# Two DMA queues for the expert weights: down from ScalarE, gate and up from SyncE

## What was changed

ScalarE asks for the down chunks in its loop, between the copy of hT and the copy of the result, in turn i those of block i. The waits on a slot's use are the same. The preload's one semaphore becomes three, one for each matrix, and the wait for it goes from SyncE's preload into the two loops, ahead of each matrix. The loads behind SyncE's loop are gone. Seven semaphores that had no use make room (not shown).

```diff
         for c in range(MOE_SLOTS):
             if c == MOE_SLOTS - 2:
                 sp.wait_ge(*mix.event("logits"))
-            moe_load(sp, m, W, c, 0).then_inc(mo.sem["mo_first"], 16)
-        sp.wait_ge(mo.sem["mo_first"], 16 * MOE_SLOTS)
+            moe_load(sp, m, W, c, 0).then_inc(mo.sem[f"mo_first{c // KD}"], 16)
         sp.wait_ge(*sg.event("bei"))
...
+def expert_loads(eng, sg, m, W, i, experts, fresh, chunks, back):
+
+    def free(c):
+        if c % KD == 0:
+            eng.wait_ge(sg.sem[f"mo_first{c // KD}"], 16 * KD)
+        return eng.wait_ge(*sg.event("used", c, loop=i, back=back))
+
+    e = eng.value_load(m[experts][0:1, bass.ds(i + 1 - back, 1)], min_val=0, max_val=EXPERTS - 1)
+    new = eng.value_load(m[fresh][0:1, bass.ds(i + 1 - back, 1)], min_val=0, max_val=1)
+    with eng.If(new == 1):
+        for c in chunks:
+            free(c)
+            moe_load(eng, m, W, c, e).then_inc(*sg.inc(f"mo_raw{c}", also=[("raw", c)], n=16))
+    with eng.If(new == 0):
+        for c in chunks:
+            free(c).then_inc(sg.sem[f"mo_raw{c}"], 16)
...
     with sp.Fori(0, count) as i:
-        loads(i, "bei", "fresh", range(0, DOWN_FROM))
-        loads(i, "bed", "freshd", range(DOWN_FROM, MOE_SLOTS))
...
+        expert_loads(sp, sg, m, W, i, "bei", "fresh", range(0, DOWN_FROM), 1)
...
     act.nop().then_inc(sg.sem["mo_y"], 32)
+    for c in range(DOWN_FROM, MOE_SLOTS):
+        act.nop().then_inc(sg.sem[f"mo_raw{c}"], 16)
     with act.Fori(0, count) as i:
...
         act.activation(m["hT"][:], b[6][:], ACT.Copy, scale=0.5).then_inc(*sg.inc("mo_act", also=[("hT", None)]))
 
+        expert_loads(act, sg, m, W, i, "bed", "freshd", range(DOWN_FROM, MOE_SLOTS), 0)
         act.wait_ge(*sg.event("y", loop=i))
```

More of the change, by code:

```diff
@@ L234 @@
     act_free dve_free act_out dve_out act_sq act_root act_hi dve_h dve_lo act_exp act_pt act_qk
-    pair_in0 pair_in1 pair_in2 pair_in3 dve_max dve_p dve_qa dve_pt dve_y dve_sum ada_out"""
+    dve_max dve_p dve_qa dve_pt dve_y dve_sum ada_out"""
+PAIR_SIGNALS = " pair_in0 pair_in1 pair_in2 pair_in3"
 PAIRS_BEFORE = {0: (0,), 2: (1, 2, 3)}
@@ L1318, in program @@
         for l in range(DEPTH):
-            sg = Signals(nc, ctx, LAYER_SIGNALS, at.setdefault(f"layer{l}", {}), f"_{l}")
+            sg = Signals(nc, ctx, LAYER_SIGNALS + ("" if l else PAIR_SIGNALS), at.setdefault(f"layer{l}", {}), f"_{l}")
             layers.append(Part(sg, l, layer_chunks(l), layers[-1] if l else None, "raw_used", "w_hi"))
@@ L1501 @@
 MIX_FIRST = mix_groups()
-MIX_SIGNALS = """mix_act mix_dve mix_pe mix_raw0 mix_raw1 mix_raw2 mix_raw3 mix_used mix_hi mix_gain mix_small mix_free_act
+MIX_SIGNALS = """mix_dve mix_pe mix_raw0 mix_raw1 mix_raw2 mix_raw3 mix_used mix_hi mix_gain mix_small mix_free_act
     mix_free_dve mix_out_act mix_out_dve mix_router mix_bias mix_split mix_terms"""
@@ L2140 @@
 UP_FROM, DOWN_FROM = KD, 2 * KD
-MOE_SIGNALS = "mo_gain mo_last mo_first mo_act mo_dve mo_pe mo_down mo_idx mo_x mo_y " + " ".join(f"mo_raw{c}" for c in range(MOE_SLOTS))
+MOE_SIGNALS = "mo_gain mo_last mo_first0 mo_first1 mo_first2 mo_act mo_dve mo_pe mo_down mo_idx mo_x mo_y " + " ".join(f"mo_raw{c}" for c in range(MOE_SLOTS))
 MOE_SEEDED = ("mo_act", "mo_dve", "mo_pe", "mo_down", "mo_x", "mo_y")
@@ L2402, in moe_load @@
     return sp.dma_start(m["ring"][:, c, :], w[:, MOE_CHUNKS[c][1], :])
-def moe_sp(sp, sg, m, W, count):
[L2407 to L2419, removed]
-    with sp.Fori(0, count) as i:
-        loads(i, "bei", "fresh", range(0, DOWN_FROM))
-        loads(i, "bed", "freshd", range(DOWN_FROM, MOE_SLOTS))
[L2426 to L2434, removed]
+def expert_loads(eng, sg, m, W, i, experts, fresh, chunks, back):
[12 more added lines that the diff above has]
+            free(c).then_inc(sg.sem[f"mo_raw{c}"], 16)
+def moe_sp(sp, sg, m, W, count):
+    with sp.Fori(0, count) as i:
+        expert_loads(sp, sg, m, W, i, "bei", "fresh", range(0, DOWN_FROM), 1)
     sp.wait_ge(sg.sem["mo_y"], count * 32 + 64)
```

## What the kernel has to compute

```python
def expert_block(args):
    xb, e = args
    gate = xb @ w_gate[e] + b_gate[e]
    up = xb @ w_up[e] + b_up[e]
    gate = jnp.minimum(gate, SWIGLU_LIMIT)
    up = jnp.clip(up, -SWIGLU_LIMIT, SWIGLU_LIMIT)
    glu = gate * jax.nn.sigmoid(SWIGLU_ALPHA * gate)
    return (glu * (up + 1.0)) @ w_down[e] + b_down[e]
```

## Where the time went without the edit

| | |
|---|---|
| median of three runs | 3004.77 us |
| profiled execution | 3001.55 us, span 2999.8 us |
| PE (TensorE) busy | 2815.4 us, 94% |
| DMA queue of SyncE (q1) | 590.80 MB |
| DMA queue of ScalarE (q10) | 15.47 MB |
| chain that ended last | PE 76%, DMA 7%, DVE 5%, SPq 5% |
| landing, median from the request | ring<-w_gate 10.8 us, ring<-w_up 13.8, ring<-w_down 14.6 |

### Profiler output for the unedited kernel

One profiled execution on the slowest core, in us unless ns is written; L12 is line 12 of the kernel. 1 busy time (PEld: TensorE's weight loads), 2 busy tenths in 40 slices (PEclk: granted clock), 3 DMA queues, 4 the chain that ended last, 5 costly groups with the idle time before them and its releaser, 6 DMA issues.

```text
span 2999.8 us, 38024 instructions
## 1 busy us (share of the span) xinstructions
PE 2815.4 (94%) x13136; PEld 1709.0 (57%) x13136; DVE 1229.9 (41%) x2117; ACT 743.8 (25%) x1068; POOL 112.6 (4%) x171
## 2 busy tenths in 40 slices
PE   7899999999999999999999969999999999999993
PEld 5686678888778677888877743333333332332221
DVE  5874767764673654333384431111111111111113
ACT  4734332222463334222233310000000000000001
POOL 0000000000000003000010000000000000000002
PEclk9999999999999999999999969999999999999997
DMA  8260345764323036242223084959889899999995
GB/s 271 78 206 29 100 135 163 227 183 120 99 84 85 15 85 191 84 112 77 87 77 97 2 321 156 406 200 402 325 318 408 315 409 410 410 410 410 410 410 192
DMA packets 399230, 638.69 MB, mean 213 GB/s; under 512 B 34640, under 2 KB 284624, under 8 KB 399136
## 3 DMA queue, kind: packets, MB, share of 16 engines
q1 hardware_dynamic: 381024, 590.80, 54.9%
q0 software_dynamic: 9376, 31.14, 3.0%
q10 hardware_dynamic: 8736, 15.47, 1.5%
HBM read 610.79 MB, written 26.54 MB: 212 GB/s over the span
## 4 chain that ended last, share of the span: by engine, by line
PE 76%; DMA 7%; DVE 5%; SPq 5%; ACT 4%; issue 2%; POOL 0%; ACTq 0%; DVEq 0%; another core or an unknown queue 0%
PE bank L2510 27%; PE bank L194 14%; PE bank L196 13%; PE bank L195 13%; DMA ring<-w_down 6%; SPq L2402 4%; PE bank L2515 1%; PE bank L1123 1%; PE bank L1082 1%; PE bank L2504 1%; PE bank L1083 1%; DVE WLO L167 1%; ACT WHI L157 1%; DMA pairs<-w_ada 1%; DVE x2t L2612 1%
## 5 line engine op out<-in xcount | busy, mean ns | idle before, releaser
L2510 PE MATMUL bank<-ring,xT 128*64 128x512 f32 x3200 | 716.1, 596 | 21.8 <-DMA ring<-w_up 8.9
L194 PE MATMUL bank<-HH,WHI 128*128 128x512 f32 x1344 | 542.9, 404 | 29.8 <-DVE WLO L167 12.1
L195 PE MATMUL bank<-HL,WHI 128*128 128x512 f32 x1344 | 530.0, 394 | 0.0
L196 PE MATMUL bank<-HH,WLO 128*128 128x512 f32 x1344 | 529.9, 394 | 0.0
L2510 PEld LDWEIGHTS bank<-ring,xT 128*64 128x64 f32 x3200 | 221.3, 137 | 463.4 <-issue 382.6
L2510 PE MATMUL bank<-ring,hT 128*64 128x512 f32 x1600 | 367.6, 597 | 16.6 <-DMA ring<-w_down 15.0
L167 DVE TENSOR_TENSOR WLO<-RAW,WHI 128x2048 fp32r<-128x2048 f32 (+1 forms) x132 | 281.4, 2133 | 107.8 <-ACT WHI L157 107.6
L194 PEld LDWEIGHTS bank<-HH,WHI 128*128 128x128 f32 x1344 | 257.0, 191 | 92.6 <-DVE WLO L167 17.7
L195 PEld LDWEIGHTS bank<-HL,WHI 128*128 128x128 f32 x1344 | 256.8, 191 | 55.0 <-issue 2.9
L196 PEld LDWEIGHTS bank<-HH,WLO 128*128 128x128 f32 x1344 | 256.4, 191 | 55.4
L2475 DVE TENSOR_SCALAR gc<-bank 128x512 f32<-128x512 f32 x50 | 34.6, 691 | 601.2 <-PE bank L2510 583.6
(11 more groups left out here) (439 smaller groups left out, 2798.2 us busy)
## 6 DMA issues: line engine op xcount, KB each, us to landing
ring<-w_gate SPq DMA_DIRECT2D x256, 512.0 KB, 10.8
ring<-w_up SPq DMA_DIRECT2D x256, 512.0 KB, 13.8
ring<-w_down SPq DMA_DIRECT2D x256, 512.0 KB, 14.6
RAW<-w_ffn_in SPq DMA_DIRECT2D x88, 512.0 KB, 5.3
RAW<-w_ada SPq DMA_DIRECT2D x40, 1024.0 KB, 5.3
RAW<-w_in SPq DMA_DIRECT2D x37, 1024.0 KB, 6.2
RAW<-w_ffn_out SPq DMA_DIRECT2D x32, 704.0 KB, 4.8
expert_results<-ysb ACTq DMA_DIRECT2D x102, 128.0 KB, 5.5
```

What stands on the lines that cost most here:

```text
L194: pe.matmul(out, lhi, rhi, start=start, stop=False)
L195: pe.matmul(out, lhi, rlo, start=False, stop=False)
L196: return pe.matmul(out, llo, rhi, start=False, stop=stop)
L2510: ins = pe.matmul(out[halves(h), :], xT[:, k % 4, halves(k // 4)], m["ring"][:, c, h * 512:(h + 1) * 512], start=False, stop=k == KD - 1)
```

## On the chip

The kernel now needs 1.9% more time.

The change made the kernel slower: 3058.07 us (median of four runs, 3054.89 to 3062.06) against 3002.85 us of the kernel before, timed beside it. The ratio is 1.0191, with a 95% interval from 1.0176 to 1.0205 (the two medians divided give 1.0184); the medians stand 55 us apart.

The account below looks back on a forecast made before the run. The prediction took TensorE to bound the expert loop from 1800 us and the transfers (410 GB/s) late on. Its terms, -6.6 + 15 + 6.9, gave about +15 us and a forecast of 3018 us, range 2994 to 3034.

Parts of the forecast that it names:

- the wait at the loop's start, -6.6 us: Start of expert loop: TensorE's 6.6 us wait for SyncE, until all 24 preloaded chunks land, should go with separate waits.
- nothing lost while TensorE bounds the loop: Expert loop from 1800 us: TensorE is the limit and the DMA engines have room, so no cost was counted.
- +15: Whole kernel: the predicted net change in us, summed from -6.6, +15 and +6.9.
- 3 us of idle DMA in each of five late repeats, 15 us: From 2400 us on: nothing outstanding when the last up chunk lands; 3 us idle in about five repeats, 15 us.
- 6.9 us more at the end, where the last down products come behind the transfers instead of beside them: Last repeat of the expert loop: 6.9 us of down products follow the transfers instead of running beside them.
- the queues don't share evenly, 2998 us: Expert loop: uneven sharing keeps the old arrival order, only the start's gain counts, 2998 us; chance of faster 0.28.

## Afterwards

### Why the direction was right and the size wrong

A stall here is TensorE's wait for weights, and a repeat runs from the end of one stall on the critical chain to the end of the corresponding one behind it: four early ones (up to about 2440 us), where TensorE was thought to be the limit, and five late ones, where the transfers are.

**The main cause.** The down weights on a second queue share the DMA engines evenly with the gate and up weights that TensorE needs before them. With the change up chunks land 2.56 us apart, before it down chunks land 1.28 us apart, and both times the engines carry 410 GB/s; in one such wait (1911 to 1932 us) SyncE's queue moves 4.29 MB and ScalarE's 4.04. When the two queues hold the chunks in the order of need (each of the three matrices halved between them, and ScalarE asking for half as many bytes again), the expert loop takes 1194.3 us, against 1250.4 us with the change and 1187.7 us with all weights on SyncE and the same waits by matrix. So 56.1 of the 62.7 us that the second queue cost the loop come from the order, and not from ScalarE's requests or from two queues as such; by the median times it is 54.4 of 68.5 us (3058.07, 3003.65 and 2989.54 us). The Trainium skill, "DMA: Bandwidth & Descriptors", section "Queues, rings and completion order", says that each DMA engine takes turns between the queues that have work for it; the doubled spacing agrees.

**Forecast faster: the wait at the loop's start, -6.6 us.** Right. With the preload awaited matrix by matrix and nothing else changed, TensorE no longer waits there, and the kernel takes 2989.54 us, a ratio of 0.9958 to before (0.9941 to 0.9974). In its profiled execution the first stall ends 6.6 us sooner after the loop's start; over the whole loop 3.6 us are left, and where the median's remaining gain of 12.8 us lies is not shown.

**Forecast: nothing lost while TensorE bounds the loop.** This step failed, and it is the first reason why +15 became +55. The prediction read the early part as bound by TensorE, with room on the DMA engines, and gave it no cost. Over 150 us the engines are not full (281 GB/s), but where a block with new weights follows another, they are: from 1904 to 1932 us they carry 410 GB/s before and after. Before, TensorE is busy for all of these 28.00 us, and its own stall, which ends on a down chunk at 1950.40 us, holds only some 2 us of waits; with the change it is busy for 22.38 us, because half of the 410 GB/s is down weights that aren't needed yet. Four such repeats take 513.6 us with the change and 486.6 with all weights on SyncE and the same waits: 27.0 us. Of these, 19.5 us are idle time of TensorE; in the other 7.5 it is busy longer with the same 2310 matmuls (485.8 us, 478.3), at a granted clock of 0.98 and not 1.00, which falls while it waits. An average over a stretch hid a limit that lasts some 30 us, and the chain of the kernel before already ran through the transfer of a down chunk at 1933.99 us.

**Forecast: 3 us of idle DMA in each of five late repeats, 15 us.** Right in kind, mis-sized by more than two. The five repeats cost 36.8 us (523.2 against 486.4), and the transfers fall from 410 to 383 GB/s from 2400 to 2900 us. The five gaps miss 5.6 to 8.0 us of transfer time each, about 33 us in all; the two longest are those right behind which TensorE's granted clock is low (0.83 over 20 us, in the others 1.00). At one gap the last up chunk is there at 2865.43 us, ScalarE's first request for down comes at 2867.77, and full rate is back by 2874: 6.2 us of transfer time are missing. The estimate of 3 us took one chunk's products (0.9) and, with no row for it, a transfer's start (2.1). But the engines already slow down before the last chunk is there (182 GB/s from 2862 to 2866 us), TensorE first has to use a down chunk, and the engines climb back over some us. With four down chunks left on SyncE's queue, behind the up chunks, the mean is back at 403 GB/s, and the five late repeats cost 8.3 us and not 36.8.

**Forecast: 6.9 us more at the end, where the last down products come behind the transfers instead of beside them.** Not a term of its own. From the end of the last stall to the last product it is 40.8 us with the change (2968.16 to 3008.97) and 35.2 with all weights on SyncE (2917.69 to 2952.93), 5.6 us more; but the first stall ends 6.8 us earlier after the loop's start (172.8 us, 179.5 there), since it ends on up chunks. The repeats alone make up the loss: 27.0 + 36.8 = 63.8 us, and 63.8 + 5.6 - 6.8 gives the 62.7 to within rounding.

**The sum.** -6.6 + 15 + 6.9 = 15.3 us on the 3004.77 us then known gives 3020 us; the forecast names 3018.

**Forecast as the strongest way to be wrong: the queues don't share evenly, 2998 us.** It didn't happen: the chunk spacing doubles. Asking for down only once the next block's up chunks had landed didn't help either (3062.32 us): down chunks then land 2.57 us apart, beside gate and up chunks of the block after, and 11.7 us of TensorE's waits there are for ScalarE, which that wait holds up.

**What stays open.** With each matrix halved between the queues 6.6 us of the loop stay lost, 5.8 of them in the four early repeats; TensorE's waits there are mostly for gate and up chunks, which come in pairs, but no run shows that the pairs are the cause. With only half of the down chunks asked for by ScalarE, 35% of the loss stays in the loop, which neither a cost of each request (half) nor the gaps alone (under a quarter) would give.

### What to carry to other kernels

On one queue the order of the requests is also the order of importance; a second queue with weights that are needed later takes half of the rate from those that are needed first. If two engines ask for weights, give each a share of every matrix in the order of need; here one queue was still faster (2989.54 us against 3003.65). Measure the waits, since waiting for each matrix by itself was the part of this change that paid. Before calling a stretch bound by compute, look for the moments inside it in which the transfers run at their limit, and ask what stands behind the last awaited transfer.

### What the runs showed of the hardware that was not expected

The transfers' total from 2400 to 2900 us is the same on one queue and on two that both have work: 410 GB/s before and 409 with each matrix halved between the queues. The Trainium skill, "DMA: Bandwidth & Descriptors", section "Issuing engines are not separate DMA queues", says that requests of different engines interleave on the same DMA engines; the runs agree.

TensorE's granted clock, 1.00 from 2400 to 2900 us before, is 0.97 with the change. Where chunks land 2.56 us apart TensorE waits 1.48 us for each (at 1923.11 and 1925.67 us), and the clock then falls: the four products at 1925.67 us take 1.97 us and not 1.08, and from 1925 to 1928 us the granted clock is 0.52, the lower level of 1.2 GHz instead of 2.4. From 1904 to 1932 us it is 0.88, where before it is 1.00. Part of this hides behind the waits for chunks, but hardly all: right behind the stall that ends at 1931.37 us, 16 products take 5.71 us, where at full clock the kernel before takes 6.18 for 28 (at 1933.48 us); the transfers behind them end by 1935 us. Over the four early repeats the same matmuls keep TensorE busy 7.5 us longer, which is the most that the clock can have cost there; no run measures it alone.
